# Latent attention with its projections transposed, and another PSUM bank for the fourth norm fill

**Profile.** The page is one execution under the profiler, slowest core; times in us unless marked ns, Lnnn a source line. Parts: engine busy times, 40 slices in busy tenths (PEclk is TensorE's granted clock), DMA queues, the critical chain, the costliest instruction groups (busy, mean ns, idle before and its releaser), DMA issues.

```text
span 1990.0 us, 29473 instructions
## 1 busy us (share of the span) xinstructions
PE 1947.4 (98%) x10724; PEld 1675.5 (84%) x10724; DVE 1373.7 (69%) x1900; ACT 1129.3 (57%) x1682; POOL 58.3 (3%) x123
## 2 busy tenths in 40 slices
PE   8999999999999999999999998999999999999998
PEld 6888988888888878888888887888888888978887
DVE  6766666766766785676676678476667667766666
ACT  6555565555555565655555555555556555556553
POOL 2000000000100000000000000000000000000000
PEclk9999999999999999999999999999999999999999
DMA  6555534556555553455555544245555555535553
GB/s 217 194 191 184 167 128 149 194 191 205 170 190 190 160 180 112 148 194 191 200 169 190 190 159 135 85 135 195 191 184 178 190 191 173 180 116 169 190 190 116
DMA packets 243040, 342.31 MB, mean 172 GB/s; under 512 B 12045, under 2 KB 194970, under 8 KB 242970
## 3 DMA queue, kind: packets, MB, share of 16 engines
q1 hardware_dynamic: 242016, 340.29, 52.0%
q10 hardware_dynamic: 954, 1.07, 0.2%
HBM read 340.27 MB, written 1.05 MB: 172 GB/s over the span
## 4 chain that ended last, share of the span: by engine, by line
PE 92%; DVE 4%; ACT 2%; DMA 1%; issue 1%; SPq 0%; POOL 0%; POOLq 0%; ACTq 0%; DVEq 0%
PE psum L473 33%; PE psum L632 32%; PE psum L640 17%; PE psum L929 4%; DVE wlo L437 2%; ACT whi L423 1%; PE psum L504 1%; PE psum L894 1%; PE psum L1569 1%; DVE xT L499 1%; PE psum L971 1%; PE psum L990 1%; PE psum L904 0%; PE psum L1543 0%; PE psum L1239 0%
## 5 line engine op out<-in xcount | busy, mean ns | idle before, releaser
L423 ACT ACTIVATE whi<-raw,gains 128x512 fp32r<-128x512 f32 (+2 forms) x896 | 568.6, 707 | 284.0 <-PE psum L640 210.1
L632 PE MATMUL psum<-xT,whi 128*128 128x512 f32 x2816 | 681.5, 393 | 12.3 <-DVE xT L499 9.8
L437 DVE SCALAR_TENSOR_TENSOR wlo<-raw,gains,whi 128x512 fp32r<-128x512 f32 (+2 forms) x896 | 608.3, 741 | 71.9 <-ACT whi L423 71.7
L632 PEld LDWEIGHTS psum<-xT,whi 128*128 128x128 f32 x2816 | 522.7, 189 | 123.5 <-DVE xT L499 14.0
L640 PEld LDWEIGHTS psum<-xT,wlo 128*128 128x128 f32 x2816 | 349.6, 192 | 7.1
L640 PE MATMUL psum<-xT,wlo 128*128 128x256 f32 x2816 | 351.8, 283 | 0.0
L748 DVE TENSOR_TENSOR gate_in_T<-psum,low 128x512 f32<-128x512 f32 x88 | 60.9, 692 | 353.7 <-ACT low L695 353.0
L473 PE MATMUL psum<-whi,xT 128*128 128x512 f32 (+2 forms) x848 | 270.8, 388 | 9.5 <-DVE mix L1748 2.4
L433 DVE TENSOR_TENSOR wlo<-raw,whi 128x2048 fp32r<-128x2048 f32 x100 | 228.6, 2286 | 43.2 <-ACT whi L419 43.2
L473 PE MATMUL psum<-whi,hidT_hi 128*128 128x512 f32 x640 | 249.0, 389 | 0.0
L473 PE MATMUL psum<-wlo,hidT_hi 128*128 128x512 f32 x640 | 249.0, 389 | 0.0
(11 more groups left out here) (192 smaller groups left out, 1433.4 us busy)
## 6 DMA issues: line engine op xcount, KB each, us to landing
raw<-in_ffn_wi SPq DMA_DIRECT2D x350, 512.0 KB, 4.6
raw<-in_ffn_wo SPq DMA_DIRECT2D x176, 512.0 KB, 4.3
raw<-in_sb_w_in SPq DMA_DIRECT2D x48, 512.0 KB, 4.6
raw<-in_ml_w_in SPq DMA_DIRECT2D x24, 512.0 KB, 4.5
raw<-in_sb_w_out SPq DMA_DIRECT2D x16, 512.0 KB, 4.2
raw<-in_ml_w_out SPq DMA_DIRECT2D x8, 512.0 KB, 4.0
raw<-in_mla_w_out SPq DMA_DIRECT2D x8, 512.0 KB, 4.0
raw<-in_mla_w_in SPq DMA_DIRECT2D x4, 512.0 KB, 4.1
```

What stands on the lines that cost most here:

```text
L423: last = act.activation(whi[:, slot, r], raw[:, slot, r], ACT.Copy, scale=gain_col(p.gain + k))
L437: last = dve.scalar_tensor_tensor(wlo[:, slot, r], raw[:, slot, r], gain_col(p.gain + k), hi[:, r], op0=ALU.mult, op1=ALU.subtract)
L632: i = pe.matmul(psum[:, 4 + blk, :], whi[:, slot, k * 2 * FC + blk * P:k * 2 * FC + (blk + 1) * P], xT[:, 4 * part + k, :, :].rearrange("p ...
```

**Old kernel.**

| what | value |
|---|---|
| median of 3 runs | 1988.41 us (1987.72 to 1989.64) |
| profiled execution, its time and its span | 1991.74 us, span 1990.0 us |
| PE (TensorE matmul) busy | 1947.4 us, 98% |
| PEld (weight loads, beside PE) busy | 1675.5 us, 84% |
| DVE (VectorE) busy | 1373.7 us, 69% |
| ACT (ScalarE) busy | 1129.3 us, 57% |
| POOL (GpSimd) busy | 58.3 us, 3% |
| chain that ended last | PE 92%, DVE 4%, ACT 2% |

**Reference program.**

```python
def mla(x, positions, w_in, g_q, w_uq, g_kv, w_ukv, w_out):
    c_q, c_kv, k_r = jnp.split(x @ w_in, [384, 640], axis=-1)          # 1024 -> 672
    qh = (rmsnorm(c_q, g_q) @ w_uq).reshape(B, S, 16, 96)              # 64 plain + 32 rotary
    q = jnp.concatenate([qh[..., :64], apply_rope(qh[..., 64:], positions)], axis=-1)
    kvh = (rmsnorm(c_kv, g_kv) @ w_ukv).reshape(B, S, 16, 128)
    k_nope, v = jnp.split(kvh, [64], axis=-1)
    k_rope = apply_rope(k_r[:, :, None, :], positions)                 # one for all heads
    k = jnp.concatenate([k_nope, jnp.broadcast_to(k_rope, ...)], axis=-1)
    # per head: softmax(causal(q k^T * 96 ** -0.5)) v
    return o.reshape(B, S, 1024) @ w_out

h = h + 0.5 * swiglu(rmsnorm(h, ln_ffn1[i]), ffn1_wi[i], ffn1_wo[i])
h = h + mix(rmsnorm(h, ln_mix[i]))
h = h + 0.5 * swiglu(rmsnorm(h, ln_ffn2[i]), ffn2_wi[i], ffn2_wo[i])
```

**Patch.** The latent attention is rewritten. The latents are projected transposed (`turned_half`), so that no transposes of latents are needed; their sums of squares come from one-column matmuls. The weights of q are laid out with the 32 rotary columns twice, and the read-out of q is one multiplication by a table (`table_q`); k's rotary part is made once and spread to all heads by a DMA. q and k come out transposed. The query's norm scale goes into the exponential's scale. Probabilities are normalised before their transposes, in two parts a group, and the value products come out transposed, so the transposes of the result are gone. In all feed-forward layers the fourth norm fill goes to bank 3 in place of bank 7, and one wait of `first_piece` is taken out.

```diff
-FILL_BANK = (0, 1, 2, 7)
+FILL_BANK = {"ffn": (0, 1, 2, 3), None: (0, 1, 2, 7)}
...
+def rope_twice(raw, hi, lo):
+
+    a = raw[:, 0:3 * GROUP * QK].rearrange("p (n d) -> p n d", d=QK)
+    b, c = (v[:, 0:3 * NCOL].rearrange("p (n d) -> p n d", d=P) for v in (hi, lo))
+    return [(a[:, :, 0:QK], b[:, :, 0:QK], c[:, :, 0:QK]), (a[:, :, NOPE:QK], b[:, :, QK:P], c[:, :, QK:P])]
+
+
+def keys_first(raw, hi, lo):
+
+    a = raw[:, 0:2 * NCOL].rearrange("p (k h d) -> p k h d", k=2, h=GROUP)
+    b, c = (v[:, 0:2 * NCOL].rearrange("p (k s h d) -> p k s h d", k=2, s=2, h=GROUP) for v in (hi, lo))
+    return [(a[:, :, :, s * NOPE:(s + 1) * NOPE], b[:, :, s, :, :], c[:, :, s, :, :]) for s in range(2)]
...
-                        for g in range(MLA_HEADS // GROUP):
-                            ps += [rows_piece(mla_w_uq[j], 0, 3, g * GROUP * QK, GROUP * QK, OWN + GAIN_Q),
-                                   rows_piece(mla_w_ukv[j], 0, 2, g * NCOL, NCOL, OWN + GAIN_KV)]
-                        s.n_blocks, s.n_plain, s.n_fills = 10, 16, 11
+                        for pair_of in (0, 2):
+                            ps += [rows_piece(mla_w_uq[j], 0, 3, g * GROUP * QK, GROUP * QK, None, rope_twice)
+                                   for g in (pair_of, pair_of + 1)]
+                            ps += [rows_piece(mla_w_ukv[j], 0, 2, g * NCOL, NCOL, None, keys_first) for g in (pair_of, pair_of + 1)]
+                        s.n_blocks, s.n_plain, s.n_fills = 0, 0, 8
...
+            if p.views:
+                for a, hi, lo in p.views(*(v[:, slot, :] for v in (raw, whi, wlo))):
+                    last = act.activation(hi, a, ACT.Copy)
+                last.then_inc(hi_ready, 1)
+                return
...
+        def fill_bank(j, g):
+            return FILL_BANK["ffn" if subs[j].kind == "ffn" else None][g]
...
-            if s.kind == "sb":
+            if s.kind != "ffn" and s.kind != "ml":
...
                 up_both(pe, slot, 0, 2)
-                pe.wait_ge(tr_read, q + 4)
                 up_both(pe, slot, 0, 3)
...
+            n0, y0 = s.piece0, s.norm_fill0 - 4
+
+            def latents_0():
+                pe.wait_ge(lo_ready, n0 + 2)
+                turned_half(pe, s, 0, 1, 0).then_inc(lat_done, 1)
+                tables()
+                turned_half(pe, s, 0, 1, 1).then_inc(piece_used, 1)
+
...
+            def stats():
+                pe.wait_ge(lsq_done, 1)
+                for n, (k0, k1) in enumerate(((0, 3), (3, 5))):
+                    for t in range(TT):
+                        for k in range(k0, k1):
+                            i = pe.matmul(psum[:, LT_K, TT * n + t:TT * n + t + 1], l_sq[:, k, t * P:(t + 1) * P], ones[:, 0:1],
+                                          start=n == 0 and t == 0 and k == 0, stop=k == k1 - 1, skip_group_check=True)
+                i.then_inc(stat_done, 1)
...
+            def turned_block(dst, slot, w0, k0, tiles, start):
+                for k in range(tiles):
+                    for a, (w, v) in enumerate(((whi, c_hi), (wlo, c_hi), (whi, c_lo))):
+                        i = pe.matmul(dst, w[:, slot, k * NCOL + w0:k * NCOL + w0 + P], v[:, k0 + k, :],
+                                      start=start and k == 0 and a == 0, stop=k == tiles - 1 and a == 2, skip_group_check=True)
+                return i
+
+            def queries(g):
+                m = n0 + LT_PIECE_Q[g]
+                pe.wait_ge(lo_ready, m + 1)
+                pe.wait_ge(c_lo_done, 2)
+                for b in range(2):
+                    if g:
+                        pe.wait_ge(lq_read, 2 * g - 1 + b)
+                    for hh in range(2):
+                        i = turned_block(psum[:, LT_Q[b], hh * SEQ:(hh + 1) * SEQ], m % RING, (2 * b + hh) * P, 0, 3,
+                                         hh == 0)
+                    i.then_inc(piece_used if b else lq_done, 1)
...
+                for part, places in enumerate((((0, 0, SEQ), (1, P, SEQ)), ((2, 2 * NCOL, P),))):
+                    pe.wait_ge(pn_done, 2 * g + part + 1)
+                    for n, start, step in places:
+                        for hh in range(GROUP):
+                            c = start + hh * step
+                            i = pe.transpose(psum[:, LT_SC[g] + n, hh * P:(hh + 1) * P], l_px[:, c:c + P], ident[:, :])
+                    i.then_inc(pT_done, 1)
...
+                for p in range(2):
+                    for kt in range(TT):
+                        for odd in range(2):
+                            hh = 2 * p + odd
+                            c, w0 = (GROUP * g + hh) * VD, 2 * NCOL + hh * P if kt else hh * SEQ
+                            i = pe.matmul(psum[64 * odd:64 * odd + 64, LT_AV[g], p * SEQ + kt * P:(p + 1) * SEQ],
+                                          lv[:, kt, c:c + VD], l_pT[:, w0:w0 + SEQ - kt * P],
+                                          start=p == 0 and kt == 0, stop=kt == 1, skip_group_check=True)
+                i.then_inc(tr_done, 1)
+
...
-            block_piece(pe, s, 0, 1, 4, False, True)
-
-            block_piece(pe, s, 1, 2, 0, True, True, lambda: latent_fill(0))
-            latent_fill(1)
-            latent_fill(2)
-            pe.wait_ge(tr_read, s.fill0 + 2)
-            q_block(0)
-            pe.wait_ge(tr_read, s.fill0 + 3)
-            kv_block(0)
-            transposes_q(0)
-            q_block(1)
-            transposes_k(0)
-            kv_block(1)
-            scores(0)
-            transposes_q(1)
-            q_block(2)
-            transposes_k(1)
-            kv_block(2)
-            transposes_p(0)
-            transposes_q(2)
-            q_block(3)
-            scores(1)
-            transposes_k(2)
-            values(0)
-            kv_block(3)
-            transposes_q(3)
-            transposes_p(1)
-            y_fill(pe, s, 0, 3)
-            transposes_k(3)
-            values(1)
-            scores(2)
-            y_fill(pe, s, 1, 7)
-            pe.wait_ge(pT_read, 2)
-            out_piece(pe, s, 0, {1: lambda: transposes_p(2)})
-            scores(3)
-            values(2)
-            out_piece(pe, s, 1, {1: lambda: y_fill(pe, s, 2, 7)})
-            transposes_p(3)
-            out_piece(pe, s, 2, {0: lambda: values(3), 2: lambda: y_fill(pe, s, 3, 7)})
-            out_piece(pe, s, 3)
...
+            pe.wait_ge(tr_read, norm_fill0(s.index) + 4)
+            latents_0()
+            latents_1()
+            stats()
+            queries(0)
+            k_rope_rows()
+            spread_row()
+            queries(1)
+            keys_values(0)
+            scores(0)
+            keys_values(1)
+            queries(2)
+            transposes_p(0)
+            queries(3)
+            scores(1)
+            keys_values(2)
+            values(0)
+            keys_values(3)
+            transposes_p(1)
+            scores(2)
+            values(1)
+            pe.wait_ge(pT_read, 4)
+            out_piece(pe, s, 0, {1: lambda: transposes_p(2)})
+            out_piece(pe, s, 1, {0: lambda: scores(3), 2: lambda: values(2)})
+            out_piece(pe, s, 2, {0: lambda: transposes_p(3), 2: lambda: values(3)})
+            out_piece(pe, s, 3)
...
+            def normalise(g, part):
+                dve.wait_ge(px_done, 2 * g + part + 1)
+                m, n, c0 = slice(4 * part, 4 * part + 4), (SEQ, P)[part], 2 * NCOL * part
+                link(dve.reciprocal(linv[:, g % 2, m], lsum[:, g % 2, m]))
+                p4 = l_px[:, c0:c0 + GROUP * n].rearrange("p (h n) -> p h n", h=GROUP)
+                dve.tensor_tensor(p4, p4, linv[:, g % 2, m].unsqueeze(2).broadcast_to((P, GROUP, n)),
+                                  ALU.mult).then_inc(pn_done, 1)
...
+            conv(3)
+            c_q_low(0, 2, SB_PAIR[0], 1)
+            c_q_low(2, 3, SB_PAIR[1], 2)
             conv(4)
-            latent_split(dve, s, 0)
-            evacuate(dve, s, 1, 2, lc[:, :, NCOL:MLA_IN])
-            latent_split(dve, s, 1)
-            latent_split(dve, s, 2)
-            dve.wait_ge(trig_done, 1)
-            dve.wait_ge(proj_read, 2 * (s.block0 + 2))
-            kr_in = lc[:, :, Q_RANK + KV_RANK:MLA_IN]
-            sin, cos = trig[:, 0:TT, :], trig[:, TT:4, :]
-            link(rope(kr_in[:, :, 0:HALF], kr_in[:, :, HALF:ROPE], kr[:, :, 0:HALF], kr[:, :, HALF:ROPE],
-                      [rope_tmp[:, n, 0:TT, :] for n in range(4)], sin, cos))
-            for t in range(TT):
-                dve.tensor_copy(lk[:, t * GROUP:(t + 1) * GROUP, NOPE:QK],
-                                kr[:, t, :].unsqueeze(1).broadcast_to((P, GROUP, ROPE)))
+            k_turn()
+            mean_squares()
             conv(5)
-            dve.wait_ge(lrms_done, 1)
-            read_q(0)
+            queries(0, 0)
+            queries(0, 1)
+            c_kv_scaled()
+            c_kv_low()
+            queries(1, 0)
             conv(6)
-            read_kv(0)
+            queries(1, 1)
             conv(7)
-            read_q(1)
+            values(0)
```

(256 more changed lines are left out.)

242 lines of the change are left out of this document (109 added, 133 removed).

**Effect.** New time over old: 0.9979, so close to no change.

The changed kernel takes 1983.9 us (median); the kernel before, in the same comparison, 1988.32 us. The ratio is 0.9979 (95% interval 0.9971 to 0.9988): 4.4 us less, where 13 to 14 us were forecast. Two of the changed kernel's thirteen executions took 2410.8 and 3235.1 us, with the TensorE clock granted at 0.75 and 0.56 of full speed over the whole run, and they are left out of the ratio. The profiled execution after took 1983.9 us with a span of 1982.1 us.

A forecast was written before the change was run, and what follows sets the result against it. The prediction took the kernel to be bound by TensorE, busy 98% of the span. Its terms summed as 1988.4 - 9 - 5 = 1974.4 us, with zero for waits; it predicted 1975 us, range 1966 to 1985.

The forecast's parts named there:

- Step 1: Feed-forward layers: with the fourth norm fill in bank 3, about 9 us of 9.8 us TensorE waits come back.
- Step 2: TensorE's own work in the attention: transposes and old value products go, q and others cost more; net about 5 us less.
- Step 3: Attention waits for DVE read-outs and exponentials: they change their place, taken as zero, within 5 us either way.
- The stall that it did count: Attention, group 2: normalisation stands behind a whole weight conversion on VectorE, 5 us idle, counted within the zero for waits.
- The danger it named for the slow side: Longer scores-to-values chain stalls TensorE 5 to 6 us in each group, a few more at the front: 1995 us; slower 0.06.

The follow-up runs named there:

- the first four experiments: Kernel before, only norm fill moved: 1976.8 us; changed kernel without that move: 1995.01 us; changed kernel, rotary-table transposes later: 1974.12 us; changed kernel, wait filled with matmuls: 1981.54 us.

**Why the prediction was wrong.**

The forecast was 1975 us (1966 to 1985 us). The time, 1983.9 us, lies inside the range near its slow end, and the gain of 4.4 us is about a third of what was forecast. The forecast added three terms: 9 us less in the feed-forward layers, 5 us less of TensorE's work in the attention, and zero for waits. The third failed.

**Main cause.** The rewritten attention does less work on TensorE, yet it costs 6.6 us when it is the only thing changed (1995.0 against 1988.4 us), mainly because it put one new wait of 7.7 us early in the stage, with matmuls at half clock behind it: TensorE's fixed order has the transposes of the rotary tables between two pieces of latent work, and the tables are the last product of a chain over three other engines. With these transposes moved behind the remaining latent matmuls, and their read-out on ScalarE moved behind the last of the squares that the statistics sum, the kernel took 1974.1 us instead of 1983.9, with the same work. That this lies so near the forecast of 1975 us is in part luck, as the terms below missed in both directions. The chain (timeline of the kernel after; VectorE's last step of the angles, ScalarE's sine, GpSimd's products, and TensorE):

```profile
1193.52 0.20 DVE L1923 TENSOR_SCALAR mix<-mix 128x64 f32<-128x64 f32 x1
```

```profile
1193.75 0.26 ACT L1784 ACTIVATE mix<-mix 128x64 f32<-128x64 f32 x1 [5.41 <-DVE mix L1923]
```

```profile
1194.55 2.95 POOL L1998 TENSOR_SCALAR mix<-mix,rstd 128x32 f32<-128x32 f32 x4
```

```profile
1189.59 0.28 PE L985 MATMUL psum<-xT,whi 128*128 128x256 f32 x1
1197.56 0.69 PE L1571 MATMUL psum<-ident,mix 128*128 128x128 f32 x2 [7.69 <-POOL mix L1998]
...
1199.75 0.41 PE L985 MATMUL psum<-xT,wlo 128*128 128x256 f32 x1
1199.97 0.63 PE L985 MATMUL psum<-xT,whi 128*128 128x256 f32 x2
1200.39 0.41 PE L985 MATMUL psum<-xT,wlo 128*128 128x256 f32 x1
...
1205.20 0.28 PE L1564 MATMUL psum<-xT,wlo 128*128 128x256 f32 x1
1205.32 0.40 PE L1564 MATMUL psum<-xT,whi 128*128 128x256 f32 x2
1205.56 0.28 PE L1564 MATMUL psum<-xT,wlo 128*128 128x256 f32 x1
```

The angles are computed on VectorE only behind a weight conversion and end at 1193.7 us; the sine, a copy and four small GpSimd instructions of 0.7 us each take until 1197.5. TensorE stood idle from 1189.9 us. The last six lines show the second price: three matmuls of 256 columns take 0.64 us (1199.75 to 1200.39) behind the wait, at half clock, and 0.36 us (1205.20 to 1205.56) later at full clock.

**Step 1, the feed-forward layers: right in its mechanism, a little small.** The prediction read 9.8 us of waits for the split of the fourth norm fill and said 9 us. With the fill moved to bank 3 and its wait taken out, and nothing else changed, the kernel took 11.6 us less. In the trace each of seven layers lost 1.7 us where the row of waits said 1.4: before, the matmul ahead of the wait would have been followed 0.23 us later, but the row counts idle time only from the end of the last matmul (0.39 us long, overlapping its successor), and the first matmuls behind the wait also came slower than their pace. Here a short wait cost some 0.3 us more than its row.

**Step 2, the work of TensorE in the attention: right in sign, partly by luck.** The prediction said 5 us less. The stage grew by 4.0 us in the traces; its named waits rose by 7.8 us (10.4 to 18.2). The loss by half clock rose by about 3 us: in the kernel after, 12.8 us of matmuls ran at half clock (5.6 behind the first wait, 3.4 and 3.8 in the two other stretches), which loses 6.4 us, against 6.8 us of matmuls before, which lose 3.4. What is left for the work is 4.0 - 7.8 - 3.0, so 6.8 us less. This is a remainder, worked out and not measured by itself. One of its parts came out by luck. The new value products (probabilities times v) were priced as eight a group at 0.22 us for 256 columns and half for 128, 1.3 us. But 0.22 us is the distance of one record in the row that fits this price, eight records in 1.89 us for the scores, and the code has four matmuls there, two records each. Eight value products are likewise 16 records, which at that pace take 2.6 us a group, as the old ones did, and the 5 us of this term would be gone. Measured were 1.45 us a group, because records of this form came every 0.09 us. The 256-column matmuls of the projections came every 0.118 us where 0.124 was taken.

**Step 3, the waits of the attention: this is the step that failed.** It said that waits would only change their place, "zero, within 5 us either way". They rose by 7.8 us. Without the wait for the tables the named waits would have been 10.5 us, against 10.4 before, so that one wait is what the term lacked. The stall that it did count, 5 us for group 2 behind a weight conversion, was there with 5.8 us; with normalisation put ahead of that conversion, on top of the late tables, the kernel took 5.7 us less (1974.1 to 1968.4 us). The term names no wait at the front of the stage: it speaks of VectorE's read-outs, of the exponentials and of normalisation, and not of the new GpSimd step and the place where TensorE asks for its result. The DMA that copies k's rotary part (2.3 us of waiting for the scores) was not in the sum either. The danger it named for the slow side, 5 to 6 us in each of the four groups of heads, came true in one group only.

**The clock, which was left out of the sum.** No term allowed for half clock behind a wait, and by the traces this cost about 3 us more than before. The granted clock over a whole run was 0.997 to 0.999 in the ten runs of the kernel before beside the first four experiments, 0.993 to 0.995 with the rewritten attention alone, 0.995 to 0.996 with the tables late. In the traces no slice is below 1.00 but in the attention and at the run's two ends, so these numbers speak of those. The profiled run of before had 0.995 and was 3.4 us slower than its median, so the two profiles differ by more than the medians, and the 4.0 us read from them understate the attention's cost: in the trace of the kernel with only the norm fill moved, the old attention took 117.8 us and not 119.4, with 3.4 us at half clock and not 6.8. The 6.6 us of the run with the attention alone is the better number. The Trainium skill, "TensorE: Matmul & The Clock Gate", Part 1, says that activity releases the throttle and that an idle TensorE falls back to 1.2 GHz. The trace agrees for the 7.7 us wait: with 7.3 us of matmuls whose result nothing reads put into it, its slice kept 1.00 where it had 0.65, and the kernel took 1981.5 us in place of 1983.9. The clock also fell, in the profiled execution of that kernel, behind one-column matmuls that count as busy.

On the queues: the Trainium skill, "PSUM — Partial Sum Buffer", section "Engine vs sequencer instructions", says that the queues of ScalarE, VectorE and GpSimdE are strict first-in, first-out. The trace agrees for VectorE: it stood idle for 5.06 us in front of a weight conversion, while the first part of the probabilities had been ready since 1263.8 us and its division came at 1269.62 us.

**What to carry to other kernels.**

When a rewrite moves steps to other engines, write down for each new product when its chain can end and when the bound engine's fixed order asks for it; saved work is easily paid back in one such place, as 7.7 us of waiting and slow clock were here against about 7 us of work. A wait at a point with independent work behind it is removed by reordering, here 9.8 us for moving six small transposes and 5.7 us for one swap on VectorE. Price a removed or added wait above its row: by the pipeline's end, and by the granted clock behind it where it is long.

**What the runs showed of the hardware.**

- Half clock can follow the one-column matmuls of the sums of squares (20 records, 2.3 us), and need not. With the wait filled, and also with the tables late, the slice from 1200 to 1210 us was granted less than 1.00 (0.96 and 0.83) although TensorE was busy for all of it, and for about 3.4 us the matmuls of 256 columns that followed came every 0.21 us in place of 0.12. With the tables late this began 1.4 us behind the last one-column matmul, and there was an idle time of 0.3 us in front of the first. In the full change the same one-column matmuls were followed by 1.00. What decides it is left open.
- A fall of the clock need not follow the same wait in each kernel. The 2.3 us wait for the DMA was followed by half clock in the full change (0.85 and 0.97), while with the late tables the wait of 2.1 us was followed by 1.00. This is left open too.
- The new value products have 64-column weights, and their outputs lie in the two halves of the partitions: eight matmuls a group, in the trace 16 records, eight of 256 and eight of 128 columns, took 1.45 us, about 0.09 us each, where eight 128-column float32 records of the scores alone came every 0.11 us.
